# A mixture-of-experts kernel: combine in float32r with the weights applied in VectorE's add, and a turned unit loop

### What is the reference?

```python
def moe_swiglu(h, w_router, b_router, w1, w3, w2):
    logits = jnp.dot(t, w_router) + b_router
    top_v, top_e = lax.top_k(logits, MOE_TOPK)          # 2 of 8
    top_w = jax.nn.softmax(top_v, axis=-1)
    ...
    def expert_block(args):                             # w1, w3: 1024 x 3584, w2: 3584 x 1024
        xb, e = args
        return jnp.dot(jax.nn.silu(jnp.dot(xb, w1[e])) * jnp.dot(xb, w3[e]), w2[e])
    yb = lax.map(expert_block, (xin, blk_e)).reshape(total, D)
    out = jnp.zeros((N + 1, D)).at[row_tok].add(yb * row_w[:, None])
```

### What does the change do?

The combine is done in float32r. The one-hot matrix (`placed`) no longer carries the weights, so that it is exact in float32r; ScalarE's copy of the expert's output is the high part, and VectorE subtracts it from PSUM for a new low part; each block of tokens takes two passes. VectorE's add becomes a multiply by the weight and an add in one instruction. `combine` now stands between the gate and the up pieces of the next expert's first unit, and the adds stand in VectorE's program ahead of the low part of that expert's fifth piece. The down banks are opened by matmuls of a single row of zeros (`zeros`), so that all down projections add, and the first unit is no longer written out ahead of the loop over units. Some buffers move.

```diff
@@ -192,7 +193,14 @@
         hidT_hi = sb("hidT_hi", [P, BLOCKS, 4, P], F32R)
         hidT_lo = sb("hidT_lo", [P, BLOCKS, 4, P], F32R)
         mix_at = sb("mix", [P, NT * D])
-        late = sb("late", [P, 7232])
+        late = sb("late", [P, 2048])
+        with nc.sbuf_tensor("attn", [P, 5184], F32) as attn:
+            pass
+        y_low = sb("y_low", [P, BLOCKS, D], F32R)
+        y_high = sb("y_high", [P, BLOCKS, D], F32R)
+        placed = sb("placed", [P, NT, S])
+        placedT = sb("placedT", [P, BLOCKS, S], F32R)
+        sb("attn_end", [P, 64])
         onehot = sb("onehot", [P, NT, S], F32R)
         xg_lo = sb("xg_lo", [P, NT, D], F32R)
         ps = ctx.enter_context(nc.psum_tensor("ps", [P, 8, BK], F32))
@@ -750,12 +757,12 @@
                 used(MOE0 + PER_EXPERT - 1, i)
                 for half in range(2):
                     for b in range(blocks):
-                        done = nc.scalar.activation(y_rows[:, b, half * BK:(half + 1) * BK],
+                        done = nc.scalar.activation(y_rows[0][:, b, half * BK:(half + 1) * BK],
                                                     ps[:, 4 + 2 * b + half, :], ACT.Copy)
-                    done.then_inc(sem("y_rows"), 1)
-                act.wait_ge(sem("weighted_T"), i + 1)
-                nc.scalar.activation(weightedT, ps[:, 3, :].rearrange("p (t s) -> p t s", t=BLOCKS), ACT.Copy)\
-                    .then_inc(sem("weightedT_ready"), 1)
+                    done.then_inc(sem("y_high"), 1)
+                act.wait_ge(sem("placed_T"), i + 1)
+                nc.scalar.activation(placedT[:], ps[:, 3, :].rearrange("p (t s) -> p t s", t=BLOCKS), ACT.Copy)\
+                    .then_inc(sem("placedT_ready"), 1)
             for t in range(NT):
                 act.wait_ge(sem("xg_full"), t + 1)
@@ -1149,10 +1156,10 @@
                     TS(onehot[:, t, :], iota_c[:], slot[:, t, bass.ds(i, 1)], None, ALU.is_equal)\
                         .then_inc(sem("onehot_ready"), 1)
-            def weighted_one_hots(i):
+            def placed_one_hots(i):
                 for t in range(NT):
-                    TS(weighted[:, t, :], iota_c[:], slot[:, t, bass.ds(i, 1)], wgt[:, t, bass.ds(i, 1)],
-                       ALU.is_equal, ALU.mult).then_inc(sem("weighted_ready"), 1)
+                    TS(placed[:, t, :], iota_c[:], slot[:, t, bass.ds(i, 1)], None, ALU.is_equal)\
+                        .then_inc(sem("placed_ready"), 1)
             def low_of_block(b, i):
@@ -1166,8 +1173,11 @@
                     low_of_block(1, i)
                 else:
                     dve.sem_inc(sem("xTe_ready_1"), 1)
-                swiglu(i * STEPS + FFN_STEPS, i, expert_pieces(make_low, i, SPLIT), ORDER, MOE0, UNITS, blocks,
-                       range(1))
+                walk = expert_pieces(make_low, i, SPLIT)
+                if i >= 1:
+                    walk.upto(MOE0 + FIRST_UP + 1)
+                    add_up(i - 1)
+                swiglu(i * STEPS + FFN_STEPS, i, walk, ORDER, MOE0, UNITS, blocks, range(1))
             def rest(i, blocks, last=False):
                 walk = expert_pieces(make_low, i, FIRST_UP + SPLIT)
@@ -1175,24 +1185,31 @@
                 if not last:
                     low_of_block(0, i + 1)
                     walk.upto(MOE0 + PER_EXPERT + SPLIT)
+                for half in range(2):
+                    dve.wait_ge(sem("y_high"), 2 * i + half + 1)
+                    for b in range(blocks):
+                        cols = slice(half * BK, (half + 1) * BK)
+                        done = TT(y_rows[1][:, b, cols], ps[:, 4 + 2 * b + half, :], y_rows[0][:, b, cols].bitcast(F32),
+                                  ALU.subtract)
+                    done.then_inc(sem("y_rows"), 1)
             def add_up(i):
                 for k, q in enumerate((0, 2, 1, 3)):
                     dve.wait_ge(sem("combined"), i * 4 + k + 1)
                     dst = acc[:, q // 2, (q % 2) * BK:(q % 2 + 1) * BK]
-                    TT(dst, dst, ps[:, 4 + q, :], ALU.add).then_inc(sem("added"), 1)
+                    STT(out=dst, in0=ps[:, 4 + q, :], scalar=wgt[:, q // 2, i:i + 1], in1=dst, op0=ALU.mult,
+                        op1=ALU.add).then_inc(sem("added"), 1)
             one_hots(0)
-            weighted_one_hots(0)
+            placed_one_hots(0)
             low_of_block(0, 0)
             by_blocks(dve, 0, begin)
             one_hots(1)
             for i in range(E - 1):
                 by_blocks(dve, i, rest)
                 by_blocks(dve, i + 1, begin)
-                add_up(i)
-                weighted_one_hots(i + 1)
+                placed_one_hots(i + 1)
                 one_hots(i + 2)
             by_blocks(dve, E - 1, lambda i, blocks: rest(i, blocks, last=True))
             add_up(E - 1)
@@ -1510,7 +1527,7 @@
                 if blocks == BLOCKS:
                     gather_half(i, 1, 0)
                     if not (isinstance(i, int) and i == 0):
-                        pe.wait_ge(sem("weightedT_ready"), i)
+                        pe.wait_ge(sem("placedT_ready"), i)
                     gather_half(i, 1, 1)
                     pe.wait_ge(sem("xTe_ready_1"), i + 1)
                 else:
@@ -1518,40 +1535,31 @@
                 pe.wait_ge(sem("xTe_ready_0"), i + 1)
                 for k in range(2):
                     up_half(range(blocks), token_block, MOE0 + k, k, i)
+
+            def rest(i, blocks, last=False):
+
+                base, per_unit = i * STEPS + FFN_STEPS, len(ORDER[4:10])
+                gates, ups = range(blocks), [2 + b for b in range(blocks)]
                 for k in range(2):
-                    up_half([2 + b for b in range(blocks)], token_block, MOE0 + 2 + k, k, i)
-
-            def rest(i, blocks, last=False):
-
-                base, per_unit = i * STEPS + FFN_STEPS, len(ORDER[4:10])
-                gates, downs = range(blocks), [2 + b for b in range(blocks)]
-
-                def gate_done(j):
+                    up_half(ups, token_block, MOE0 + 2 + k, k, i)
+                pe.wait_ge(sem("added"), i * 4 + 4)
+                for b in range(blocks):
+                    for half in range(2):
+                        mm(ps[:, 4 + 2 * b + half, :], zeros[:].broadcast_to([1, P]), zeros[:].broadcast_to([1, BK]),
+                           start=True, stop=False)
+                with pe.Fori(0, UNITS - 1) as j:
+                    n, at = j * per_unit + MOE0 + 4, MOE0 + 4
                     pe.wait_ge(sem("gate_ready"), after(base, j, blocks - 1, blocks))
-
-                def next_gate_and_down(j, n, first):
-
-
-                    at = MOE0 + 4
-                    gate_done(j)
                     up_half(gates, token_block, n, 0, i, at)
                     turn_hidden(base, j, blocks)
                     up_half(gates, token_block, n + 1, 1, i, at + 1)
                     pe.wait_ge(sem("hidT_ready"), after(base, j, blocks - 1, blocks))
-                    if first:
-                        pe.wait_ge(sem("added"), i * 4 + 4)
                     for k in range(2):
-                        down_half(n + 2 + k, k, blocks, first and k == 0, False, i, at + 2 + k)
-
-                next_gate_and_down(0, MOE0 + 4, True)
-                with pe.Fori(1, UNITS - 1) as j:
+                        down_half(n + 2 + k, k, blocks, False, False, i, at + 2 + k)
                     for k in range(2):
-                        up_half(downs, token_block, j * per_unit + MOE0 + 2 + k, k, i, MOE0 + 2 + k)
-                    next_gate_and_down(j, j * per_unit + MOE0 + 4, False)
+                        up_half(ups, token_block, n + 4 + k, k, i, at + 4 + k)
                 end = MOE0 + PER_EXPERT
-                for k in range(2):
-                    up_half(downs, token_block, end - 4 + k, k, i)
-                gate_done(UNITS - 1)
+                pe.wait_ge(sem("gate_ready"), after(base, UNITS - 1, blocks - 1, blocks))
                 if not last:
                     gather_half(i + 1, 0, 0)
                 turn_hidden(base, UNITS - 1, blocks)
@@ -1560,24 +1568,27 @@
                 pe.wait_ge(sem("hidT_ready"), after(base, UNITS - 1, blocks - 1, blocks))
                 for k in range(2):
                     down_half(end - 2 + k, k, blocks, False, k == 1, i)
-                pe.wait_ge(sem("weighted_ready"), NT * i + NT)
+                pe.wait_ge(sem("placed_ready"), NT * i + NT)
                 for b in range(BLOCKS):
                     for t in range(NT):
                         turned = nc.tensor.transpose(ps[:, 3, b * S + t * P:b * S + (t + 1) * P],
-                                                     weighted[:, t, b * P:(b + 1) * P], ident[:])
-                turned.then_inc(sem("weighted_T"), 1)
+                                                     placed[:, t, b * P:(b + 1) * P], ident[:])
+                turned.then_inc(sem("placed_T"), 1)
             def combine(i, blocks):
-                pe.wait_ge(sem("weightedT_ready"), i + 1)
```

(29 more changed lines are left out.)

### What does the profiler show before the change?

How to read it: one execution, slowest core, us unless ns; L and a number is a source line. 1 busy time by engine, 2 the same in 40 slices (tenths; PEclk the granted TensorE clock), 3 DMA queues, 4 the chain that set the end, 5 groups by cost and what they waited for, 6 DMA issues and landing times.

```text
span 1718.1 us, 20922 instructions
## 1 busy us (share of the span) xinstructions
PE 1592.3 (93%) x8080; PEld 1310.8 (76%) x8081; DVE 1215.2 (71%) x963; ACT 972.5 (57%) x781; POOL 14.1 (1%) x52
## 2 busy tenths in 40 slices
PE   1689899989887999998999999999999999999996
PEld 1467788878676788887788788788788788887884
DVE  8974554456546344444888888887987988888885
ACT  5354534444442333443677677677677677676773
POOL 2000000000000000000000000000000000000000
PEclk9589999999986899999999999999999999999998
DMA  4229455545412355555799999999999998999990
GB/s 120 58 60 343 146 180 191 193 159 165 138 53 83 104 191 195 192 174 173 265 375 333 342 377 333 341 374 335 342 372 334 345 370 328 352 367 331 347 377 26
DMA packets 189481, 424.47 MB, mean 247 GB/s; under 512 B 14016, under 2 KB 19264, under 8 KB 189248
## 3 DMA queue, kind: packets, MB, share of 16 engines
q1 hardware_dynamic: 188688, 420.94, 69.3%
q0 software_dynamic: 720, 2.62, 0.4%
HBM read 418.82 MB, written 1.05 MB: 244 GB/s over the span
## 4 chain that ended last, share of the span: by engine, by line
PE 88%; DVE 8%; ACT 2%; issue 2%; POOL 0%; DVEq 0%; ACTq 0%; POOLq 0%
PE ps L1210 27%; PE ps L1212 26%; PE ps L1211 26%; PE ps L1240 2%; PE ps L1577 2%; PE ps L1498 2%; PE ps L1353 1%; DVE s_ca L887 1%; DVE s_wint L886 1%; DVE s_ca L885 1%; DVE xn L999 1%; DVE x L1001 1%; ACT xn L486 0%; PE ps L1342 0%; DVE late L1008 0%
## 5 line engine op out<-in xcount | busy, mean ns | idle before, releaser
L939 DVE TENSOR_TENSOR low<-raw,high 128x2048 fp32r<-128x2048 f32 x393 | 897.6, 2291 | 347.4 <-ACT high L509 346.7
L509 ACT ACTIVATE high<-raw 128x2048 fp32r<-128x2048 f32 x393 | 752.2, 1916 | 346.4 <-PE ps L1212 332.4
L1210 PE MATMUL ps<-high,xT_hi 128*128 128x512 f32 x1376 | 547.5, 398 | 13.6 <-issue 6.1
L1212 PE MATMUL ps<-high,xT_lo 128*128 128x512 f32 x1376 | 539.1, 392 | 0.0
L1211 PE MATMUL ps<-low,xT_hi 128*128 128x512 f32 x1376 | 538.5, 391 | 0.0
L1210 PEld LDWEIGHTS ps<-high,xT_hi 128*128 128x128 f32 x1376 | 260.2, 189 | 69.3 <-issue 8.6
L1212 PEld LDWEIGHTS ps<-high,xT_lo 128*128 128x128 f32 x1376 | 260.0, 189 | 55.0
L1211 PEld LDWEIGHTS ps<-low,xT_hi 128*128 128x128 f32 x1376 | 260.5, 189 | 53.8 <-issue 1.4
L1210 PE MATMUL ps<-high,hidT_hi 128*128 128x512 f32 x592 | 233.0, 394 | 2.6 <-DVE hidT_lo L957 2.6
L1211 PE MATMUL ps<-low,hidT_hi 128*128 128x512 f32 x592 | 231.4, 391 | 0.0
L1212 PE MATMUL ps<-high,hidT_lo 128*128 128x512 f32 x592 | 231.4, 391 | 0.0
(11 more groups left out here) (281 smaller groups left out, 807.9 us busy)
## 6 DMA issues: line engine op xcount, KB each, us to landing
raw<-in_moe_w SPq DMA_DIRECT2D x336, 1024.0 KB, 5.4
raw<-in_ffn_w SPq DMA_DIRECT2D x31, 1024.0 KB, 5.1
raw<-in_s_w_glu SPq DMA_DIRECT2D x8, 1024.0 KB, 10.9
raw<-in_w_kv SPq DMA_DIRECT2D x8, 1024.0 KB, 5.1
raw<-in_w_q SPq DMA_DIRECT2D x4, 1024.0 KB, 5.1
raw<-in_w_o SPq DMA_DIRECT2D x4, 1024.0 KB, 5.3
s_bc<-in_bc SPq DMA_DIRECT2D x1, 2048.0 KB, 11.9
raw<-in_ffn_w SPq DMA_DIRECT2D x4, 512.0 KB, 4.6
```

Of the source, the lines that this page charges most:

```text
L509: nc.scalar.activation(high[:, n % SPLIT, :], raw[:, n % RING, :], ACT.Copy)\
L939: TT(low[:, n % SPLIT, :], raw[:, n % RING, :], high[:, n % SPLIT, :].bitcast(F32), ALU.subtract)\
L1210: mm(out, left[0], right[0], start=first, stop=False)
L1212: return mm(out, left[1], right[0], start=False, stop=last)
```

### What were the times without the change?

| what | value |
|---|---|
| time, median of three (lowest to highest) | 1715.95 us (1714.2 to 1716.3) |
| the profiled execution: its time, its span | 1720.32 us, 1718.1 us |
| TensorE matmul busy | 1592.3 us, 93% of the span |
| VectorE busy | 1215.2 us, 71% |
| ScalarE busy | 972.5 us, 57% |
| chain that ended last, TensorE's share | 88% |
| chain that ended last, VectorE's share | 8% |

### What happened to the run time?

Change in run time: -0.44%.

The changed kernel takes 1709.33 us, the median of eight runs (1706.11 to 1712.37), against 1715.95 us before (1713.99 to 1720.16). The ratio is 0.9956, with a 95% interval of 0.9945 to 0.9967: 6.6 us less, and faster.

A forecast was written before the change was run, and what follows sets the result against it. TensorE was taken to set the time in the expert stage, with VectorE having little left over. Gains of 3.6, 2.3 and 1.6 us less a cost of 0.9 gave 6.6 us less: 1708.5 us, range 1701 to 1715.

The forecast's parts named there:

- TensorE sets the time, and a block saves 1.6 us: Expert stage: TensorE is the bound; the float32r combine takes 1.6 us less for each of nine blocks, about 14.5 in all.
- Opening the banks costs 0.45 us per block: Down banks: two added zero matmuls per block of tokens cost TensorE 0.45 us, or 4 us in all.
- After the change TensorE waits for VectorE, so a change of experts gains only 0.6 us: One-block change: TensorE reaches the down projection about 1.2 us earlier, waits for VectorE; gain about 0.6 us, six give 3.6.
- The change after the two-block expert gains 2.3 us: Change of experts behind the expert with two blocks: its larger combine gives about 2.3 us.
- The last combine gains its full 1.6 us: Last combine: gives its full 1.6 us because nothing but two short subtractions stands before it.
- The last change is like the others: Last change of experts: given no term of its own, counted among the six that gain about 0.6 us each.
- 0.9 against: Start of the expert stage: opening the first expert costs 0.9 us.

### Why the prediction came out right in its sum, and not in its steps

The forecast was 1708.5 us and the kernel takes 1709.3. **The main cause of the gain is the combine in float32r, set where VectorE can keep up.** Each float32r combine of one block holds TensorE for 1.81 us, where the float32 one took 3.43. With the float32 combine put back alone, the time from one expert to the next was 126.74 us instead of 125.12, and the kernel took 1717.6 us, 8.3 us more, so that nothing of the gain was left. With the new combine alone, in the old place and with the adds late as before, the kernel took 1716.2 us, and the interval (0.26% less to 0.14% more) does not tell it from before. So neither half gains without the other.

- *TensorE sets the time, and a block saves 1.6 us:* right. The measured saving was 1.62 us, and doubling the new combine's matmuls cost 1.82 us for each expert.
- *Opening the banks costs 0.45 us per block:* too small. Two openings add about 0.7 us, and expert 0, with four, took 1.4 us more in all. The two matmuls of a single row of zeros, 512 columns each, and the two starts behind and before them are 0.32 us apart, where their neighbours are 0.23.
- *After the change TensorE waits for VectorE, so a change of experts gains only 0.6 us:* wrong. It gained 1.01 us, in each of the five middle ones, which is about the 1.62 us less the 0.7 of the opening, and TensorE waited for nobody: VectorE ended its low part 0.5 us before the down projection began. The sum of VectorE's durations ran some 0.6 us long, because operations that follow each other start before the last record ends (two low parts of 2.29 us take 4.48). The thought behind the step was sound in another place. With the adds left late, TensorE did wait 1.71 us, and the saving was gone; without the openings it waited 0.37 us.
- *The change after the two-block expert gains 2.3 us:* wrong in size. It gained 7.8. The larger combine accounts for 3.2 (16 passes, 0.43 us apart before and 0.23 after), less 0.7 for the opening. The rest, 5.3, the forecast did not have: TensorE sat idle for 2.18 us there instead of 5.94, which is 3.8, and then ran at the full clock, where before seven passes came 0.43 us apart, which is about 1.5. This came only with the turned loop and the early combine together: with the loop not turned the gap was 5.72 us, and with the turned loop alone 6.35.
- *The last combine gains its full 1.6 us:* a little over half. The stretch behind the last output copy is 0.9 us shorter. Before, each of VectorE's four adds waited for its float32 matmul, 0.86 us apart; now they follow each other without a wait, 0.66 us apart, and they, not the matmuls, set the pace there.
- *The last change is like the others:* missed, and the largest step. The last expert took 5.2 us more than before. TensorE sat idle for 4.18 us ahead of that expert's own copy of the code, and its clock fell to half for thirteen passes. With one copy of the instructions for all experts the gap was gone, the last expert took 123.2 us instead of 132.2, and the kernel 1701.6 us. That kernel also kept TensorE busy at the end of the last expert, which is 1.6 us of the 9.

The forecast of 6.6 us counted 3.6 in the changes between one-block experts, 2.3 and 1.6 at the ends, and 0.9 against. Measured were 5.0, 7.8, 0.9, then 1.4 and 5.2 against, together 7.1 by the traces and 6.6 by the medians. The agreement is one of cancelling errors: a first change 5.5 us better and a last one nearly 6 us worse than counted. Idle time and clock at these two places swing by 5.3 us one way and some 6 us the other, and what is left is the combine's.

That the gap at the last change is the arrival of instructions is shown. It stands at the first entry into a separate copy of the code and goes when there is no such copy. In each of the six kernels that have the gap and the separate copy, a packet of 16 KB of instructions starts 2.5 to 2.7 us before TensorE's next matmul, on a DMA queue that is silent as long as TensorE's loop over the experts repeats: before the change (gap 0.17 us), after it (4.18), with the new combine alone (2.24), with the float32 combine put back (0.56), with the loop not turned (4.02) and with the combine doubled (2.48). With the turned loop alone the packet comes as well, and the wait for the adds hides it; with one copy for all experts there is none. Counted from the combine's first matmul, that packet starts at 1.1 to 1.6 us before the change, with the new combine alone and with the float32 combine put back, and at 3.4 to 3.6 us in the changed kernel, with its combine doubled and with its loop not turned. So of the 3.6 us between 0.56 and 4.18, 1.6 is the longer combine in front and 2 is a fetch that starts later; why it starts later no run here explains.

At the first change the gap was 1.9 to 2.8 us in the four of the eight traced kernels that have both the turned loop and the early combine, and 5.7 to 6.4 us in the four others. Instruction packets start on the same queue there, the first two some 5 us apart (at 803.1 and 807.9 us before, at 800.0 and 804.8 after the change). In the four others TensorE goes on 2.7 to 2.9 us behind the start of the second, so it had waited for both; in the four with the short gap it goes on before the second has come. Why it needs the second sooner in some kernels, no run here isolates; where the code lies against the packets' borders is a guess.

By the Trainium skill, "Runtime: NRT & Kernel Launch", section "Instruction fetch mechanics", a taken branch to a target outside the fetched window forces a fetch before execution goes on. The trace agrees at the first arrivals (2.18 and 4.18 us, with their instruction packets); the branches of the five middle changes, into code that has run before, show no such gap and no packet on that queue.

### What carries over to other kernels?

When a faster matmul frees one engine, follow the queue of the engine that feeds it: here the same combine was worth nothing with the adds behind the low parts, and 1.6 us per expert with the adds and the combine ahead. Read the first and the last turn of a loop by themselves. A section of code that runs once can cost several microseconds on its first entry, and work taken away just ahead of it is given back; one copy of the code brought a further 7.7 us. An opening that lets a loop be written without its first turn moves a wait to an earlier place (some 24 us lost here by itself), so it must come with the move of whatever it waits for.

### What did the runs show of the hardware?

- A float32 matmul of 512 columns is recorded as two passes 0.43 us apart, 0.86 us in all; two float32r matmuls do the same work in 0.45 us.
- An idle time of TensorE of 4.02 us or more was followed by 6 to 13 passes 0.43 us apart (granted clock 0.5). Shorter ones went either way: 2.18 and 2.24 us left the clock up, 2.48 and 2.79 us did not, and 1.75 us did in two middle changes of one kernel and not in the three that followed.
- First entry into a section of TensorE's code cost 0.17 to 6.35 us of idle time that no wait on another engine explains. A packet of 16 KB of instructions started 2.5 to 2.9 us before TensorE went on, where it had to wait for that packet; two such packets one behind the other made the gaps of 5.7 us and more.
